# Own tokens from the tiles of all tokens, whole first transfers, a last weight tile in two parts, one output transfer per queue

### What does this kernel compute?

```python
h = rms_norm(x, norm_mix)
q, k, v, u, z = split(h @ w_in)              # w_in: 1024 x 2560
y_b = moba_attention(q, k, v, rel_bias)      # 8 heads of 64, causal, relative bias
y_a = chunked_gmlp(u, z, ln_g, ln_b, w_spatial, b_spatial)
y = concat(rms_norm(y_b, out_norm_b), rms_norm(y_a, out_norm_a))
x = x + y @ w_out                            # w_out: 1024 x 1024
h = rms_norm(x, norm_ffn)
x = x + (silu(h @ w_gate) * (h @ w_up)) @ w_down   # d_ff = 2816
out = rms_norm(x, norm_final)
```

### What was edited?

Four things change. The own tokens are copied by ScalarE out of each landed `xT` tile, turned by eight TensorE products with the identity during the u/q stage, and copied by VectorE from PSUM bank 7 to `xres`; the load of `x_own` is gone. The first x tile and the first weight tile are each one 512 KB transfer, no longer two of 256 KB, and their users wait for the whole. The last w_down tile comes in two transfers, each with a quarter of the columns for either half of the bank, and its products are made in the same two parts. The output is one transfer of 64 rows by 512 columns from each of the two queues, no longer two from each, and each queue waits for both scalings.

```diff
--- before.py
+++ after.py
@@ -150,6 +150,7 @@
         late = sb("late", [P, 6, D])
         raw = sb("raw", [P, RAW, D])
         hz = sb("hz", [P, KT, P])
+        x_own = sb("x_own", [P, KT, OWN])
 
         kT = sb("kT", [P, PAIRS, SEQ])
         v = sb("v", [P, TT, HALF])
@@ -225,10 +226,11 @@
         ss_2, ms_2, rs_2, ss_3, ms_3, rs_3 = col(1), col(1), col(1), col(1), col(1), col(1)
 
         landed = [sem(f"landed{s}") for s in range(len(PLACES))]
-        x_first_landed, w_first_landed = sem("x_first_landed"), sem("w_first_landed")
+        half_landed = sem("half_landed")
         gain_landed, smalls_landed, rel_landed, mask_landed = (sem("gain_landed"), sem("smalls_landed"),
                                                                sem("rel_landed"), sem("mask_landed"))
-        wsp_landed, rows_landed, xres_landed = sem("wsp_landed"), sem("rows_landed"), sem("xres_landed")
+        wsp_landed, rows_landed, own_ready = sem("wsp_landed"), sem("rows_landed"), sem("own_ready")
+        own_turned, xres_ready = sem("own_turned"), sem("xres_ready")
         rel_stored, near_landed, out_landed = sem("rel_stored"), sem("near_landed"), sem("out_landed")
 
         const_step, const_ready, fold_ready, q_zeroed = (sem("const_step"), sem("const_ready"), sem("fold_ready"),
@@ -303,6 +305,10 @@
         def wait_used(eng, kind, n):
             eng.wait_ge(w_used, UNIT[kind, n] + 1)
 
+        def quarters(rows):
+
+            return rows.rearrange("p (s c n) -> p c s n", s=2, c=2)
+
         def hi_of(k):
             return w_hi[:, k % SPLIT, :]
 
@@ -355,6 +361,7 @@
                     kind, i = LOADS[BEFORE[r]]
                     if kind == "x":
                         sp.wait_ge(sq_ready, i + 1)
+                        sp.wait_ge(own_ready, i + 1)
                         sp.wait_ge(h_lo_ready, 2 * i + 2)
                         sp.wait_ge(hz_ready, i + 1)
                     elif UNITS[i][0] == "kv":
@@ -369,13 +376,10 @@
                     place = place_of(SLOT[r]).rearrange("p (k n) -> p k n", k=2)
                 else:
                     place = place_of(SLOT[r])[:, 0:src.shape[1]]
-                if r == 0:
-                    w_src, w_place = source(LOADS[1]), place_of(SLOT[1])
-                    sp.dma_start(place[:, 0], src[:, 0]).then_inc(x_first_landed, 16)
-                    sp.dma_start(w_place[:, 0:HALF], w_src[:, 0:HALF]).then_inc(w_first_landed, 16)
-                    sp.dma_start(w_place[:, HALF:D], w_src[:, HALF:D]).then_inc(landed[SLOT[1]], 16)
-                    sp.dma_start(place[:, 1], src[:, 1]).then_inc(landed[SLOT[0]], 16)
-                elif r > 1:
+                if r == len(LOADS) - 1:
+                    for c, landing in enumerate((half_landed, landed[SLOT[r]])):
+                        sp.dma_start(quarters(place)[:, c], quarters(src)[:, c]).then_inc(landing, 16)
+                else:
                     sp.dma_start(place, src).then_inc(landed[SLOT[r]], 16)
                 if r == 22:
                     sp.dma_start(w_sp[:, :, :], t["w_sp"]).then_inc(wsp_landed, 16)
@@ -389,16 +393,12 @@
                     sp.dma_start(gain2, t["norm_ffn"]).then_inc(smalls_landed, 16)
                     sp.dma_start(norm_b, t["norm_b"]).then_inc(smalls_landed, 16)
                     sp.dma_start(b_sp[0:OWN, :], t["b_sp"]).then_inc(smalls_landed, 16)
-                if r == 33:
-                    for s in range(2):
-                        own, part = slice(s * OWN, (s + 1) * OWN), slice(s * HALF, (s + 1) * HALF)
-                        sp.dma_start(xres[own, :], t["x_own"][:, part]).then_inc(xres_landed, 16)
-
+
+
+            sp.wait_ge(fin_by_act, 1)
             sp.wait_ge(fin_by_dve, 1)
-            for s in range(2):
-                sp.dma_start(t["out"][:, s * HALF + BY_ACT:(s + 1) * HALF], out_row[s * OWN:(s + 1) * OWN, BY_ACT:])\
-                  .then_inc(out_landed, 16)
-            sp.wait_ge(out_landed, 64)
+            sp.dma_start(t["out"][:, 0:HALF], out_row[0:OWN, :]).then_inc(out_landed, 16)
+            sp.wait_ge(out_landed, 32)
 
         @block.gpsimd
         def _(pool):
@@ -411,7 +411,6 @@
             pool.memset(q_pair[:, :, :], 0.0).then_inc(q_zeroed, 1)
 
             pool.wait_ge(gain_landed, 16)
-            pool.wait_ge(x_first_landed, 16)
             for j in range(4):
                 wait_landed(pool, ("x", j))
                 pool.tensor_tensor(hz[:, 2 * j:2 * j + 2, :], x_of(j)[:, :, SEQ - P:SEQ],
@@ -484,14 +483,13 @@
                 wait_landed(a, ("x", j))
                 if j >= 2:
                     a.wait_ge(sq_added, j - 1)
+                a.activation(x_own[:, 2 * j:2 * j + 2, :], x_of(j)[:, :, SEQ - OWN:SEQ], ACT.Copy).then_inc(own_ready, 1)
                 a.activation(sq[:, j % 2, :], raw_of(("x", j)), ACT.Square).then_inc(sq_ready, 1)
 
-            a.wait_ge(w_first_landed, 16)
+            wait_w(a, "kv", 0)
             hi_half(0)
-            wait_w(a, "kv", 0)
             hi_half(1)
             split_hi(1)
-            a.wait_ge(x_first_landed, 16)
             square(0)
 
             a.wait_ge(rel_ready, 1)
@@ -598,9 +596,8 @@
             a.wait_ge(gained, 1)
             a.activation(out_row[:, 0:BY_ACT], out_row[:, 0:BY_ACT], ACT.Copy, scale=rs_3).then_inc(fin_by_act, 1)
             a.wait_ge(fin_by_act, 1)
-            for s in range(2):
-                a.dma_start(t["out"][:, s * HALF:s * HALF + BY_ACT], out_row[s * OWN:(s + 1) * OWN, 0:BY_ACT])\
-                 .then_inc(out_landed, 16)
+            a.wait_ge(fin_by_dve, 1)
+            a.dma_start(t["out"][:, HALF:D], out_row[OWN:P, :]).then_inc(out_landed, 16)
 
         @block.vector
         def _(dve):
@@ -632,7 +629,7 @@
                    .then_inc(fold_ready, 1)
             dve.tensor_copy(halves[:, :, :], ident[0:2, 0:2].unsqueeze(2).broadcast_to([2, 2, OWN])).then_inc(halves_ready, 1)
             dve.wait_ge(gain_landed, 16)
-            dve.wait_ge(x_first_landed, 16)
+            wait_landed(dve, ("x", 0))
             split_x(0)
             lo_half(0)
             lo_half(1)
@@ -663,6 +660,10 @@
                 dve.tensor_tensor(kT[:, f, :], kT[:, f, :], rs_keys[:, :], ALU.mult).then_inc(k_ready, 1)
 
 
+            dve.wait_ge(own_turned, 1)
+            dve.tensor_copy(xres[:, :], ps[:, 7, :]).then_inc(xres_ready, 1)
+
+
             dve.wait_ge(rows_turned, 1)
             dve.tensor_copy(vecT, ps[:, 3, 256:268]).then_inc(vec_ready, 1)
 
@@ -753,7 +754,7 @@
 
             dve.wait_ge(ss_a_done, 1)
             dve.tensor_scalar(ms_a, ps[:, 7, 0:1], 1.0 / HALF, EPS, ALU.mult, ALU.add).then_inc(ms_a_ready, 1)
-            dve.wait_ge(xres_landed, 32)
+            dve.wait_ge(xres_ready, 1)
             dve.wait_ge(rs_a_ready, 1)
             wait_used(dve, "a", 3)
             dve.scalar_tensor_tensor(out=xres[:, :], in0=ps[:, 1, :], scalar=rs_a, in1=xres[:, :], op0=ALU.mult,
@@ -881,6 +882,13 @@
                     pe.wait_ge(rows_landed, 64)
                     pe.wait_ge(k_taken_dve, 2)
                     pe.transpose(ps[:, 3, 256:268], vec_row[:, :], ident[0:12, 0:12]).then_inc(rows_turned, 1)
+                if k == 5:
+                    pe.wait_ge(own_ready, 4)
+                    pe.wait_ge(v_ready, TT)
+                    for c in range(KT):
+                        last = pe.matmul(ps[c // 4 * OWN:(c // 4 + 1) * OWN, 7, c % 4 * P:(c % 4 + 1) * P],
+                                         x_own[:, c, :], ident[:, :], start=True, stop=True)
+                    last.then_inc(own_turned, 1)
             u_last.then_inc(u_done, 1)
 
             def project_z(ks):
@@ -891,6 +899,8 @@
             def scores(f):
                 pe.wait_ge(k_ready, f + 1)
                 pe.wait_ge(v_ready, f + 1)
+                if f == 3:
+                    pe.wait_ge(xres_ready, 1)
                 pe.matmul(ps[:, 4 + f, :], q_pair[:, f, :], kT[:, f, :], start=True, stop=True).then_inc(scores_done, 1)
 
             def turn_prob(f):
@@ -1021,12 +1031,25 @@
                         last = pe.transpose(ps[:, c, f * P:(f + 1) * P], gu_row[b % 2][:, cols], ident[:, :])
                     last.then_inc(gu_turned, 1)
 
+            def down_last(b, f):
+
+                pe.wait_ge(act_ready, 2 * b + f // 4 + 1)
+                w = quarters(w_of("d", KT * b + f))
+                for c in range(2):
+                    if c:
+                        wait_w(pe, "d", KT * b + f)
+                    else:
+                        pe.wait_ge(half_landed, 16)
+                    part = slice(c * HALF // 2, (c + 1) * HALF // 2)
+                    pe.matmul(ps[low, 2, part], act[b % 2][:, f, :], w[:, c, 0, :], start=False, stop=c == 1)
+                    last = pe.matmul(ps[high, 2, part], act[b % 2][:, f, :], w[:, c, 1, :], start=False, stop=c == 1)
+                last.then_inc(w_used, 1)
+
             def down(b, tiles):
                 for f in tiles:
                     wait_w(pe, "d", KT * b + f)
```

(6 more changed lines are left out.)

### Where does the old version spend its time?

How to read it: one execution, slowest core, us unless ns; L and a number is a source line. 1 busy time by engine, 2 the same in 40 slices (tenths; PEclk the granted TensorE clock), 3 DMA queues, 4 the chain that set the end, 5 groups by cost and what they waited for, 6 DMA issues and landing times.

```text
span 178.2 us, 1895 instructions; the slowest of 8 cores (176.9 to 178.2 us)
## 1 busy us (share of the span) xinstructions
PE 155.3 (87%) x707; PEld 80.3 (45%) x707; DVE 46.5 (26%) x98; ACT 40.7 (23%) x63; POOL 29.2 (16%) x34
## 2 busy tenths in 40 slices
PE   0799999999999999987997999999999966777660
PEld 0378888888885334436642332343333522211110
DVE  3463345643234334756324000010000100010010
ACT  2243234222025164494301000230020102010011
POOL 3040764994205000001011100000000000000001
PEclk9999999999999999999999999999999999999996
DMA  6899999999999999999999999999999999999502
GB/s 138 203 321 326 301 289 299 326 331 320 279 345 305 312 285 363 321 313 324 329 320 320 310 335 308 343 360 323 309 329 316 308 301 352 335 331 335 212 11 59
DMA packets 17985, 52.79 MB, mean 296 GB/s; under 512 B 2689, under 2 KB 3510, under 8 KB 17976
## 3 DMA queue, kind: packets, MB, share of 16 engines
q1 hardware_dynamic: 16876, 52.13, 91.3%
q10 hardware_dynamic: 1100, 0.54, 1.4%
HBM read 52.39 MB, written 0.27 MB: 295 GB/s over the span
## 4 chain that ended last, share of the span: by engine, by line
PE 50%; issue 41%; DVE 3%; DMA 2%; POOL 1%; ACT 1%; POOLq 0%; SPq 0%; DVEq 0%
PE ps L805 8%; PE ps L806 8%; PE ps L807 8%; PE ps L888 4%; PE ps L963 4%; PE ps L872 4%; PE ps L894 2%; DMA prob<-in_w_in 2%; PE ps L1007 2%; PE ps L826 1%; PE ps L832 1%; PE ps L941 1%; PE ps L835 1%; PE ps L879 1%; PE ps L932 1%
## 5 line engine op out<-in xcount | busy, mean ns | idle before, releaser
L1009 PE MATMUL ps<-raw,near 128*64 128x512 f32 (+1 forms) x60 | 25.2, 562 | 0.0
L1007 PE MATMUL ps<-raw,near 128*64 128x512 f32 (+1 forms) x60 | 25.0, 560 | 0.2 <-DVE near L773 0.2
L1007 PEld LDWEIGHTS ps<-raw,near 128*64 128x64 f32 x60 | 7.8, 137 | 14.9 <-issue 14.5
L805 PE MATMUL ps<-w_hi,h 128*128 128x512 f32 x32 | 13.0, 408 | 0.0
L806 PE MATMUL ps<-w_lo,h 128*128 128x512 f32 x32 | 12.9, 404 | 0.0
L807 PE MATMUL ps<-w_hi,h 128*128 128x512 f32 x32 | 12.8, 401 | 0.0
L464 POOL TENSOR_TENSOR small<-small 128x1 f32<-128x1 f32 x1 | 0.5, 549 | 71.8 <-DVE small L794 71.8
L963 PE MATMUL ps<-raw,rs_keys 128*64 128x512 f32 x16 | 8.4, 614 | 4.0 <-DMA raw<-in_w_down 4.0
L1007 PE MATMUL ps<-late,near 128*64 128x512 f32 (+1 forms) x24 | 9.7, 542 | 2.3 <-DMA late<-in_w_up 1.5
L574 ACT ACTIVATE sq<-ps,small 128x512 f32<-128x512 f32 (+1 forms) x6 | 3.6, 649 | 34.8 <-PE ps L1009 34.8
L963 PE MATMUL ps<-raw,u_act 128*64 128x512 f32 x20 | 9.4, 600 | 1.9 <-DMA raw<-in_w_down 1.7
(11 more groups left out here) (196 smaller groups left out, 269.6 us busy)
## 6 DMA issues: line engine op xcount, KB each, us to landing
raw<-in_w_down SPq DMA_DIRECT2D x18, 512.0 KB, 19.0
raw<-in_w_in SPq DMA_DIRECT2D x16, 512.0 KB, 18.3
raw<-in_w_gate SPq DMA_DIRECT2D x10, 512.0 KB, 19.3
raw<-in_w_up SPq DMA_DIRECT2D x10, 512.0 KB, 19.0
raw<-in_w_out SPq DMA_DIRECT2D x8, 512.0 KB, 14.4
raw<-in_w_gate SPq DMA_DIRECT2D x5, 384.0 KB, 18.2
raw<-in_w_up SPq DMA_DIRECT2D x5, 384.0 KB, 16.4
late<-in_w_gate SPq DMA_DIRECT2D x3, 512.0 KB, 19.7
```

Source lines behind the costliest of these rows:

```text
L805: pe.matmul(dst, st[0], mv[0], start=start, stop=False)
L1007: g_last = pe.matmul(ps[low, bank, 0:n * P], h2[:, k, :], g[:, cols], start=k == 0, stop=k == KT - 1)
L1009: u_last = pe.matmul(ps[high, bank, 0:n * P], h2[:, k, :], u[:, cols], start=k == 0, stop=k == KT - 1)
```

### How long did it take before?

| what | value |
|---|---|
| time, median of 3 runs | 178.39 us (177.98 to 178.65) |
| profiled execution, its own time | 180.03 us |
| its span, slowest core (5) | 178.2 us |
| spans of cores 0 to 7, us | 177.3, 177.8, 177.6, 177.3, 178.2, 178.2, 176.9, 177.1 |
| granted TensorE clock, cores 0 to 7 | 0.989, 0.990, 0.937, 0.935, 0.990, 0.991, 0.992, 0.995 |
| granted clock of core 3 in 100-145 us, 145-165 us | 0.91, 0.81 |
| busy on core 5: TensorE, VectorE, ScalarE, GpSimd | 155.3, 46.5, 40.7, 29.2 us |
| DMA share and rate, core 5, 0-5 us, 5-10 us | 0.68 at 125 GB/s, 0.86 at 235 GB/s |
| the same, 20-40 us, 140-150 us | 1.01 at 319 GB/s, 1.01 at 324 GB/s |
| six 128x128 transposes (L1021), together | 0.87 us |

### Faster or slower?

New time over old: 0.9938, so faster.

The changed kernel takes 177.81 us (median of 20 runs) against 178.45 us before (20 runs). The ratio is 0.9938, with a 95% interval of 0.9918 to 0.9958: 0.6% faster, or 1.1 us. The ratio is formed from the compared executions alone, and two of the changed kernel's 20, 179.13 and 199.06 us, are left out of it as slow ones, while the medians are of all 20 and by themselves differ by 0.4%. The forecast was 176.9 us against 178.39, 0.8% faster, in a range of 175.9 to 178.6.

What follows compares the result with a forecast made beforehand. Mostly bound by the weight stream, but by TensorE on a lowered-clock core: savings of 0.8, 0.4 and 0.6 us sum to 1.8, DMA-bound cores ending near 176.5 us, a slowed core up to 178; predicted 176.9 us, range 175.9 to 178.6.

Steps and rivals of the forecast that it cites:

- The load of x_own: Weight stream: removing two x_own transfers, 256 KB at about 320 GB/s, saves 0.8 us of stream.
- The last tile in two parts: Last w_down tile, taken in 1.12 us: multiplying half before the second part lands saves about 0.4 us.
- the mis-sized term: Output: one transfer per queue instead of two saves half of the 1.24 us issue time, 0.6 us.
- The late start: Kernel start: with whole first transfers TensorE starts near 9 us, not at 5.57 us.
- 2 us of lag at the second weight tile: TensorE at the second tile: first products run without gaps, so 2 us of lag is expected, not 3.5.
- The eight products that turn own tokens: TensorE: they cost about 1.1 us, judged from six similar transposes that took 0.87 us.
- Cores at a lowered clock: Core 3, clock 0.81 from about 115 us: waits cannot hide the added 3 us; ends at about 178.1 us.
- the way to the other side: Lowered-clock core bound by TensorE: late start costs 3.5 us in full, time 179.4 us.
- The step that fell short: Core 3's end: 177.3 + 3.1 - 1.7 - 0.6, about 178.1 us, with 1.7 us subtracted.
- its 1.8 us: Sum of savings on a core that waits for DMA: 1.8 us; such cores end near 176.5 us.

### Why was the prediction right, and where a term was off?

**The outcome and its main cause.** The kernel became 0.6% faster (medians 177.81 us against 178.45, ratio 0.9938, interval 0.9918 to 0.9958), where 0.8% was forecast: about 1.1 us by the ratio against 1.5 us. The main cause is that the own tokens are no longer loaded a second time (`x_own`): the stream of weights, which sets the end on a core at full clock, carries 0.26 MB less. With only that load put back into the changed kernel, on one chip at full clock, the mean core span rose from 173.08 to 173.98 us, and the kernel was no longer distinguishable from the one before (0.9977, interval 0.9947 to 1.0008), while the whole change was at 0.9899 (0.9851 to 0.9946) beside it.

**What the load cost.** The load of x_own, 256 KB at about 320 GB/s, was put at 0.8 us, and 0.90 us was measured, uncertain by about 0.25 us. The bytes are enough to explain it; that nothing else has a share is not shown.

**The last tile in two parts.** With half of the last w_down tile multiplied before its second part lands, about 0.4 us was to go. From the first product of the second last tile to the square there were 2.32 to 2.40 us with one transfer and 2.04 us with two parts, and 2.38 us again when the single transfer was put back. That is 0.33 us, read from the traces, as the time cannot show it.

**One output transfer per queue: the mis-sized term.** The forecast took half of the 1.24 us that a queue needs to issue two transfers, 0.6 us. Measured, the time from the end of the scaling to the end of the span is 3.21 us with one transfer from each queue and 3.36 us with two: 0.15 us. Two small transfers (48 and 80 KB) land 2.3 and 2.1 us after their issue, one of 128 KB 2.7 and 2.4 us after, so the larger size takes back 0.3 to 0.4 us of the 0.6 us saved. Each queue also holds its transfer back until both scalings are done, and what that costs was not measured by itself. The Trainium skill, page "DMA: Bandwidth & Descriptors", section "Anatomy of one DMA — SWDGE (gpsimd) path", says of a transfer issued by GpSimd that its fixed cost of about 2 us is mostly completion and not setup; these transfers come from other queues, and their 2.1 to 2.7 us from issue to landing are of that size, but no run here splits them into setup and completion.

**The late start.** With whole first transfers TensorE was to start near 9 us, and 8.0 to 9.6 us came out; 2 us of lag at the second weight tile were expected, and 1.9 us came out (17.88 against 15.98 us). The eight products that turn own tokens took 1.4 us and not 1.1. The 1.1 was scaled from six transposes, each of which is one record in the trace, while the eight products are 16 records. On cores at full clock all of this went into the waits for w_down, as argued: with the first transfers split again, beside the changed kernel, the mean core span was 173.14 against 173.08 us, equal within about 0.25 us.

**Cores at a lowered clock.** The forecast said that a core whose clock falls has no waits left to hide the late start, and put it at 178.1 us, 0.8 us over the same core before, with 179.4 us as the way to the other side. The direction is right and the size was too small. On a chip where one die was held between 0.90 and 0.95 of full clock, cores at 0.92 to 0.935 ended at 175.9 us before and at 179.4 us after, 3.5 us later, TensorE never waited for weights on the core whose waits were read, and the medians of all executions were 178.83 and 182.30 us. The step that fell short is the 1.7 us of waits for w_down (1.4 and 0.3 us in two rows of core 3) that the sum took off as slack: the kernel before already ended 1.1 us later on these cores than on those at 0.952 to 0.975 (174.8 us), so they can have had little of it left, and 1.9 us of lag and 1.4 us of products come near to the 3.5 us. This is argued from the times, as no trace of the kernel before was kept there. With the own tokens taken from the tiles and all else as before, such cores lost 0.8 us. The other 2.7 us belong to the rest of the change, of which only the whole first transfers make TensorE later (first product at 8.3 us against 6.0). They were not run alone at that clock, but on another chip cores at 0.912 to 0.918 ended at 178.3 us before, at 179.4 us with everything changed but the first transfers, and at 181.3 us with everything changed but x_own, which was loaded again; that points the same way. In the compared executions behind the 0.6% no core of the changed kernel was slowed, so this explains nothing of that number.

**Spans and times.** The forecast took its 1.8 us from a time of the kernel (178.39 us) but built its 178.1 us for the lowered clock on a span of one core (177.3 us) and set it beside the times. In both profiled executions the time lay 1.8 us above the slowest span (180.03 against 178.2 us, 178.33 against 176.5 us), and that span came from an execution 1.6 us above its kernel's median. The two errors nearly cancel, which is luck. The 179.4 us of the way to the other side does not follow either: the same sum with 3.5 us of lag in place of 2 gives 179.6 us.

**The sum.** At full clock 0.90 + 0.33 + 0.15 + 0 is 1.38 us, and the mean core moved by 1.41 us. That the two agree to 0.03 us is partly luck, as each mean is uncertain by more. 1.8 us were forecast, and nearly all of the difference is the output term (0.45 us). In the runs with x_own loaded again beside it, the changed kernel gained 1.0% (interval 0.5 to 1.5) instead of the 0.6% (0.4 to 0.8) of the first comparison. The intervals overlap, and whether the two truly differ stays open: the core spans of the kernel before are known in the first comparison from one execution alone.

### What carries over to other kernels?

Where DMA engines are busy from start to end and TensorE waits at the last tiles, price a change by the bytes that it takes from the stream, and treat work added to TensorE before that as free only up to the waits that the slowest-clocked core has, not the typical one. Do not price an output transfer by its issue time alone: read issue to landing for both sizes. Before comparing two profiles, compare each profiled execution with the median of its kernel, and trust intervals inside a core over differences of whole spans.

### What was not expected of the hardware?

The granted clock was often lowered for pairs of cores (0 and 1, 2 and 3, 4 and 5, 6 and 7) and not for a die at once: 0.937 and 0.935 on cores 2 and 3 of the profile before, while 0 and 1 stood at 0.99. It is no rule: on another chip all four cores of a die stood at 0.927 to 0.930 in one profiled execution, and in later runs on that chip no core was below 0.98. On the chip where parts of the change were first undone, such a pair cost the kernel before nothing (177.4 us at 0.94, 177.6 us at full clock), and it cost the changed kernel with x_own loaded again 1.2 us (178.1 against 176.8): the same clock is free or not, depending on the slack that TensorE has left.

The cores of one execution spread over 2 to 3 us in the mean, and over 1.0 to 5.2 us in single executions, although all do the same work at the same clock (172.8 to 176.5 us in the profile after). The slowest core of the changed kernel lay 1.35 us above the mean of the eight in the last runs on that chip (174.43 against 173.08 us), as much as the whole change is worth, and the time of the kernel is that of the slowest.
